# Down projection of a transformer block: another order of the products, other places for the weight blocks, and the last gate on VectorE

**Profiler page.** How to read it: one execution, slowest core, us unless ns; L and a number is a source line. 1 busy time by engine, 2 the same in 40 slices (tenths; PEclk the granted TensorE clock), 3 DMA queues, 4 the chain that set the end, 5 groups by cost and what they waited for, 6 DMA issues and landing times.

```text
span 2724.6 us, 40311 instructions
## 1 busy us (share of the span) xinstructions
PE 2631.8 (97%) x15228; PEld 2312.6 (85%) x15228; DVE 1936.7 (71%) x2798; ACT 1056.9 (39%) x1411; POOL 277.6 (10%) x275
## 2 busy tenths in 40 slices
PE   7999999999999999999999999999999979899897
PEld 6777888888888888888899999999999967777676
DVE  6878888833333477654678889888888866577667
ACT  5443333433333322222554444444444433333332
POOL 0000100100000111232000000000000010001134
PEclk9999999999999999999999999999999989999999
DMA  9967676533333477776344454454445584656752
GB/s 360 307 188 219 182 207 178 159 101 98 98 101 93 140 248 237 229 236 200 90 149 136 158 163 134 157 163 147 144 156 165 184 311 155 239 205 213 262 177 85
DMA packets 387002, 488.48 MB, mean 179 GB/s; under 512 B 19236, under 2 KB 314424, under 8 KB 386200
## 3 DMA queue, kind: packets, MB, share of 16 engines
q1 hardware_dynamic: 346896, 348.80, 40.9%
q0 software_dynamic: 34304, 131.48, 13.8%
q10 hardware_dynamic: 5640, 5.89, 0.6%
HBM read 416.37 MB, written 69.74 MB: 178 GB/s over the span
## 4 chain that ended last, share of the span: by engine, by line
PE 82%; DMA 6%; DVE 5%; issue 2%; ACT 1%; POOL 1%; SPq 1%; DVEq 0%; POOLq 0%; ACTq 0%
PE bank L784 12%; PE bank L786 12%; PE bank L785 12%; PE bank L1111 10%; PE bank L1114 10%; PE bank L1113 10%; PE bank L1177 3%; PE bank L1178 3%; PE bank L1179 3%; PE bank L865 2%; DMA ww<-in_w_ffn_out 2%; DMA y_tm<-y_t 1%; PE bank L949 1%; DVE lo_ring L2107 1%; DMA mov<-u_fm 1%
## 5 line engine op out<-in xcount | busy, mean ns | idle before, releaser
L1111 PE MATMUL bank<-mov,w_slot 128*128 128x256 f32 x2240 | 632.0, 282 | 0.8 <-ACT blocks L1530 0.8
L1114 PE MATMUL bank<-mov,w_slot 128*128 128x256 f32 x2240 | 631.6, 282 | 0.0
L1113 PE MATMUL bank<-mov,w_slot 128*128 128x256 f32 x2240 | 631.5, 282 | 0.0
L784 PE MATMUL bank<-h_hi,w_hi 128*128 128x512 f32 x1248 | 492.7, 395 | 0.0
L786 PE MATMUL bank<-h_hi,w_lo 128*128 128x512 f32 x1248 | 486.9, 390 | 0.0
L785 PE MATMUL bank<-h_lo,w_hi 128*128 128x512 f32 x1248 | 485.9, 389 | 0.0
L1659 DVE TENSOR_TENSOR w_lo<-w_raw,w_hi 128x1024 fp32r<-128x1024 f32 x188 | 233.6, 1243 | 304.9 <-ACT w_hi L1197 304.5
L1111 PEld LDWEIGHTS bank<-mov,w_slot 128*128 128x128 f32 x2240 | 426.9, 191 | 1.1 <-ACT blocks L1530 1.0
L1113 PEld LDWEIGHTS bank<-mov,w_slot 128*128 128x128 f32 x2240 | 427.2, 191 | 0.0
L1114 PEld LDWEIGHTS bank<-mov,w_slot 128*128 128x128 f32 x2240 | 426.9, 191 | 0.0
L1197 ACT ACTIVATE w_hi<-w_raw 128x1024 fp32r<-128x1024 f32 x188 | 199.0, 1060 | 487.7 <-PE bank L786 380.3
(11 more groups left out here) (296 smaller groups left out, 3915.4 us busy)
## 6 DMA issues: line engine op xcount, KB each, us to landing
w_raw<-in_w_ffn_in SPq DMA_DIRECT2D x352, 256.0 KB, 3.1
w_raw<-in_w_ada SPq DMA_DIRECT2D x128, 512.0 KB
u_fm<-u_stage POOLq DMA_DIRECT2D x22, 1792.0 KB, 8.4
w_raw<-in_w_in SPq DMA_DIRECT2D x128, 256.0 KB
w_raw<-in_w_in SPq DMA_DIRECT2D x60, 512.0 KB
ramp_w<-in_w_ada SPq DMA_DIRECT2D x24, 1024.0 KB, 13.0
w_raw<-in_w_out SPq DMA_DIRECT2D x32, 512.0 KB
mov<-u_fm POOLq DMA_DIRECT2D x7, 2048.0 KB, 10.6
```

Source lines behind the costliest of these rows:

```text
L784: nc.tensor.matmul(bank[b][:], lhsT=whi[:, cols], rhs=xh, start=first_k, stop=False)
L1111: nc.tensor.matmul(dst, lhsT=wh, rhs=xh, start=s == 0 and t == 0, stop=False, skip_group_check=True)
L1113: nc.tensor.matmul(dst, lhsT=wh, rhs=xl, start=False, stop=False, skip_group_check=True)
L1114: mm = nc.tensor.matmul(dst, lhsT=wl, rhs=xh, start=False, stop=last, skip_group_check=True)
```

**Starting point.**

| | before |
|---|---|
| median of three runs | 2728.28 us (2724.64 to 2728.41) |
| the profiled execution's own time | 2726.23 us |
| its span | 2724.6 us |
| PE busy / DVE busy / ACT busy / POOL busy | 2631.8 / 1936.7 / 1056.9 / 277.6 us |
| granted TensorE clock, mean over the run | 0.985 |
| DMA | 488.48 MB, mean 179 GB/s |

**Reference program.**

```python
x = x + gate1 * (merged @ w_out[l])
h2 = rms_norm(x, norm2_w[l]) * (1.0 + scale2) + shift2
g, u = jnp.split(h2 @ w_ffn_in[l], 2, axis=-1)
x = x + gate2 * ((jax.nn.silu(g) * u) @ w_ffn_out[l])
```

**Change tried.** The chunks have 6, 8 and 8 pairs instead of 8, 8 and 6. The product with block b22 comes fourth and that with b21 sixth; the other five keep their places. Block b21 (`ww` before) has no places of its own: it is loaded into `zw`, after b22's low half has been made there, with one place per step instead of two places in turn. Of u, the first chunk's blocks for the first three products are loaded first, and the blocks of the other four products later, in the order of the products. Of the three `y_t` tiles, one serves two of the four output parts and the others change between the other two. The residual has one buffer instead of two and is loaded from ScalarE's queue; TensorE transposes it into free banks as before, and VectorE adds it straight from there. VectorE also multiplies by gate2, in place of GpSimd, and ScalarE's copies of the transposed residual are gone.

```diff
-CHUNKS = (8, 8, 6)
+CHUNKS = (6, 8, 8)
...
-PRODUCTS = ((1, "b11", "a"), (3, "t", "c"), (5, "r", "a"), (2, "b21", "b"), (4, "q", "a"), (6, "b22", "c"), (0, "n", "a"))
+PRODUCTS = ((1, "b11", "a"), (3, "t", "c"), (5, "r", "a"), (6, "b22", "c"), (4, "q", "a"), (2, "b21", "b"), (0, "n", "a"))
+
+Y11, Y22, Y12, Y21 = range(4)
+ADDED = {0: Y11, 1: Y22, 2: Y12, 3: Y12, 4: Y22, 5: Y11, 6: Y21}
...
-        ww = [at(f"ww{d}", STORE + (32 + 2 * d) * T, 2 * S) for d in range(2)]
...
-        x2t = [at(f"x2t{d}", H + (46 + 2 * d) * T, 2 * S) for d in range(4)]
-        x2f = [at("x2f0", RAW + 6 * T, 2 * S), at("x2f1", WHI, 2 * S)]
+        x2f = at("x2f", STORE + 32 * T, 2 * S)
+        g2b = [at(f"g2b{d}", STORE + (34 + d) * T, S) for d in range(2)]
...
-            def load_b21(i, d):
-                m = S_BASE[i] + d
-                if m >= 2:
-                    before = (i, d - 2) if d >= 2 else (i - 1, GROUPS[i - 1][3] - 2 + d)
-                    sp.wait_ge(*formed(before[0], "n", before[1]))
-                elif m == 0:
-                    sp.wait_ge(u_stored, 16 * FG)
-                load_w(i, d, 1, 0, ww[m % 2], g_landed[m % 2])
+            def load_b21(i):
+                for d in range(GROUPS[i][3]):
+                    sp.wait_ge(lo_p, NV + step_no(i, 3, d) + 1)
+                    load_w(i, d, 1, 0, zw[d], x_landed[d])
...
+                for d in range(GROUPS[i][3]):
+                    if d not in new:
+                        sp.wait_ge(*formed(i - 1, "n", d))
+                    load_w(i, d, 1, 1, zw[d], x_landed[d])
...
             def turn_residual(i, e):
-                m = 4 * (i - NG + OG) + e
-                spare = PAIR_A[(i + 1) % 2]
-                if e == 0:
+                if e == Y12:
+                    pe.wait_ge(*evicted(i - 1, 5))
+                    if i > NG - OG:
+                        pe.wait_ge(gated, gated_no(i - 1, Y21))
+                elif e == Y22:
                     pe.wait_ge(*evicted(i - 1, 6))
+                elif e == Y11:
+                    pe.wait_ge(gated, gated_no(i, Y22))
                 else:
-                    pe.wait_ge(xt_copied, 2 * TB + m)
-                pe.wait_ge(xr_landed[m % 2], 16 * (D_I + m // 2 + 1))
+                    pe.wait_ge(*evicted(i, 5))
+                pe.wait_ge(*residual_got(i, e))
...
-                    if c > 0 and n == 0:
-                        pe.wait_ge(mov_landed[idx], 16 * (c + 1))
-                    if c == LAST_C and 2 <= idx < 6:
-                        turn_residual(i, idx - 2)
+                    if c > 0 and n == 0 or i == 0 and idx >= 3:
+                        pe.wait_ge(mov_landed[idx], 16 * (c + (2 if 3 <= idx < CHUNKS[0] else 1)))
                 if i == 0 and idx == 0:
                     pe.wait_ge(mov_landed[2 * d], 16)
                     pe.wait_ge(mov_landed[2 * d + 1], 16)
-                if i == 0 and idx == 1 and d == steps - 1:
-                    pe.wait_ge(mov_rest, 32)
...
-            def copy_residual(i, e):
...
+            def load_residual(i, e):
+                n = gated_no(i, e)
+                if n == 1:
+                    act.wait_ge(u_stored, 16 * FG)
+                else:
+                    act.wait_ge(x_turned, 4 * TB + n - 1)
+                k0 = (GROUPS[i][1] * 2 + Y_COLS[e]) * 4
+                act.dma_start(x2f[:].rearrange("p (k n) -> p k n", k=4),
+                              y_fm[k0:k0 + 4, :, TOKENS[e] * P:TOKENS[e] * P + HB].rearrange("k p n -> p k n")
+                              ).then_inc(residual_got(i, e)[0], 16)
...
+            def gate_2(i, e):
...
+                v.tensor_tensor(two(y_at(i, e)), two(y_at(i, e)), g2b[Y_COLS[e]][:, None, :].to_broadcast([P, 2, S]),
+                                ALU.mult).then_inc(gate_mul, 1)
+
+            def add_residual(i, e):
+                dve.wait_ge(gate_mul, gated_no(i, e))
+                dve.wait_ge(x_turned, 4 * TB + gated_no(i, e))
+                for t in range(2):
+                    b = (PAIR_B if e in (Y12, Y21) else PAIR_A[(i + 1) % 2])[t]
+                    op = v.tensor_tensor(tile(y_at(i, e), t), bank[b][:], tile(y_at(i, e), t), ALU.add)
+                op.then_inc(gated, 1)
...
-                if s < PAIRS - 1:
-                    pool.dma_start(dst, src).then_inc(mov_landed[s], 16)
-                else:
...
+                pool.dma_start(dst[:, 1:6:2], src[:, 1:6:2]).then_inc(mov_landed[s], 16)
...
-            for s in range(PAIRS):
+            for s in range(CHUNKS[0]):
                 load_first_mov(s)
                 if s == 3:
                     store_u(FG - 2)
+            pool.wait_ge(e_unit, NV + done_no(0, 0))
+            load_mov(0, 3)
+            load_mov(0, 4)
             store_u(FG - 1)
+            load_mov(0, 5)
+            load_mov(0, 6)
...
-            def scale_add(r):
...
-                nc.gpsimd.tensor_tensor(y, y, g2b[:, n0:n0 + S][:, None, :].to_broadcast([P, 2, S]), ALU.mult
-                                        ).then_inc(gate_mul, 1)
-                pool.wait_ge(xt_copied, 2 * TB + m + 1)
-                pool.wait_ge(gate_mul, gated_no(r))
-                nc.gpsimd.tensor_tensor(y, y, two(x2t[m % 4]), ALU.add).then_inc(gated, 1)
```

More of the change, by code:

```diff
@@ L100 @@
 NV = len(UNITS)
-assert sum(CHUNKS) == FG and CHUNKS[0] == PAIRS and all(n % 2 == 0 for n in CHUNKS)
-PRODUCTS = ((1, "b11", "a"), (3, "t", "c"), (5, "r", "a"), (2, "b21", "b"), (4, "q", "a"), (6, "b22", "c"), (0, "n", "a"))
+assert sum(CHUNKS) == FG and max(CHUNKS) == PAIRS and all(n % 2 == 0 for n in CHUNKS)
+PRODUCTS = ((1, "b11", "a"), (3, "t", "c"), (5, "r", "a"), (6, "b22", "c"), (4, "q", "a"), (2, "b21", "b"), (0, "n", "a"))
+Y11, Y22, Y12, Y21 = range(4)
+ADDED = {0: Y11, 1: Y22, 2: Y12, 3: Y12, 4: Y22, 5: Y11, 6: Y21}
+LAST_OF = {Y12: 3, Y22: 4, Y11: 5, Y21: 6}
 OG = D // (2 * S)
@@ L223, in build_block @@
         xw = [at(f"xw{d}", RAW + 2 * d * T, 2 * S) for d in range(4)]
-        yw = [at(f"yw{d}", FORGET + (4 + 2 * d) * T if d < 3 else WHI, 2 * S) for d in range(4)]
-        zw = [at(f"zw{d}", (WHI + 2 * T, WHI + 4 * T, STORE + 24 * T, STORE + 26 * T)[d], 2 * S) for d in range(4)]
-        ww = [at(f"ww{d}", STORE + (32 + 2 * d) * T, 2 * S) for d in range(2)]
+        yw = [at(f"yw{d}", FORGET + (4 + 2 * d) * T if d < 3 else STORE + 24 * T, 2 * S) for d in range(4)]
+        zw = [at(f"zw{d}", WHI + 2 * d * T if d < 3 else STORE + 26 * T, 2 * S) for d in range(4)]
         hi_ring = [at(f"hi_ring{d}", (WHI + 8 * T, WHI + 12 * T, FORGET)[d], 2 * S, F32R) for d in range(RING2)]
@@ L357, in build_block @@
         y_landed = [sem(f"y_landed{n}") for n in range(3)]
-        mov_rest, y_stored, g2_moved = sem("mov_rest"), [sem(f"y_stored{n}") for n in range(3)], sem("g2_moved")
+        y_stored, g2_out, g2_got = [sem(f"y_stored{n}") for n in range(3)], sem("g2_out"), sem("g2_got")
         gate_mul, gated, last_steps, out_stored = sem("gate_mul"), sem("gated"), sem("last_steps"), sem("out_stored")
@@ L505, in build_block @@
         FILL = (18, 4, 7, 0, 0)
-        TOKENS = (TB // 2, 0, TB // 2, 0)
-        Y_COLS = (0, 1, 1, 0)
+        TOKENS = {Y11: TB // 2, Y22: 0, Y12: TB // 2, Y21: 0}
+        Y_COLS = {Y11: 0, Y22: 1, Y12: 1, Y21: 0}
         PAIR_A, PAIR_B, PAIR_C = ((7, 0), (3, 2)), (5, 1), (6, 4)
@@ L521, in x_landed_2, with z_landed_2 @@
         def x_landed_2(i, d):
-            return e_raw[d], 32 * NV // RING + 16 * (i + 1)
+            before = sum(1 for g in GROUPS[:i] if g[3] > d)
+            return e_raw[d], 32 * NV // RING + 16 * (before + 1)
         def y_landed_2(i, d):
[L525 to L530, removed]
-            m = S_BASE[i] + d
-            return g_landed[m % 2], 32 * (G_N // 2) + 16 * (m // 2 + 1)
+            before = sum(1 for g in GROUPS[:i] if g[3] > d)
+            return raw_landed[d], 32 * ((D_U + 2 * D_N * D_I) // RING) + 16 * (before + 1)
+        def z_landed_2(i, d, half):
+            before = sum(1 for g in GROUPS[:i] if g[3] > d)
+            return x_landed[d], 16 * (2 * before + half + 2)
         def formed(i, what, d):
@@ L553, in evicted, with y_place, y_slot, y_at @@
             return ev_dve, 7 * (FG - PG) + 2 * (4 * first + 7 * (i - first) + idx + 1)
-        def y_place(r, dram):
-            i, e = divmod(r, 4)
+        def y_place(i, e, dram):
             n0 = (GROUPS[i][1] * 2 + Y_COLS[e]) * S
             return dram[TOKENS[e]:TOKENS[e] + 2, :, n0:n0 + S].rearrange("t p n -> p t n")
[L561 to L568, removed]
+        def y_slot(i, e):
+            if e in (Y12, Y21):
+                return 2, 2 * i + (e == Y21)
+            return (i + (e == Y22)) % 2, i
+        def y_at(i, e):
+            return y_t[y_slot(i, e)[0]]
+        def y_free(i, e):
+            slot, use = y_slot(i, e)
+            return y_stored[slot], 16 * use
+        def y_got(i, e):
+            slot, use = y_slot(i, e)
+            return y_landed[slot], 16 * (use - (2 * OG if slot == 2 else OG) + 1)
+        def gated_no(i, e):
```

(215 more changed lines are left out.)

56 lines of the change are left out of this document (23 added, 33 removed).

**Effect.** Run time went down by 2.4%.

| | before | after |
|---|---|---|
| median | 2726.88 us (2724.64 to 2728.41, 4 runs) | 2660.51 us (2657.33 to 2662.65, 4 runs) |
| ratio after / before | | 0.9756, 95% interval 0.9739 to 0.9773 |
| span of the profiled execution | 2724.6 us | 2661.1 us |
| granted TensorE clock, mean | 0.985 | 0.994 |

The change made the kernel 66 us faster (2726.88 - 2660.51); 55 were forecast, and the time lies within the range. The spans of the two profiles differ by 63.5 us, and all of it lies in the last stage. These are the stretches of the changed kernel that answer to the earlier trace rows (stretch, its length, then busy us and count of PE, PEld, DVE, ACT and POOL, PEclk, DMA share, GB/s). Its last matmul ends at 2656 us instead of 2713.

The account below looks back on a forecast made before the run. TensorE's own work, about 440 us, was taken to bound the 511 us down projection, the rest being waits. Gains of 58 us and 4 us of new waits gave 2728 - 58 + 4 = 2674, rounded to 2673; range 2650 to 2697.

Parts of the forecast that it names:

- Low halves: Down projection: with a place for every step of the fourth weight block, about 26 us of TensorE's waits come back.
- This allowance: Last stage: 4 us of new waits, from VectorE's added work delaying low halves and the short first chunk's fetch behind it.
- The start: Start of the last stage: smaller loads of u in the order of use save 9 of a 10.5 us wait.
- The residual: Last stage: the first residual, costing 11.6 us behind a store queue, gives back about 10 us when loaded early.
- The strongest way to slower: One residual buffer serves all eight turns; if the seven later turns each cost 11.6 us, the time is 2754 us.
- The tail: After the last matmul: without GpSimd, still busy there for 6.50 us, the tail loses 4 us.
- Busy time given back: Last stage: fewer gaps return about 9 of the 12 us by which TensorE's busy time exceeds the undisturbed pace.

**Why the prediction was right.**

The direction and the main cause were right. The kernel became 66 us faster chiefly because TensorE no longer waits for the low halves of the fourth weight block. Before, that block had two places; each was refilled only after a difference had been formed from it, so loads followed each other every 7.2 us while a step's matmuls take 2.8 us. TensorE waited 31.9 us in 14 waits for low halves, and the trace puts 26.3 us of it, in 10 waits, down to this block, which is the 26 us that the forecast named. With one place per step kept, and the chunks, the loading of u and the multiplications by gate2 put back as they were, all waits for low halves were 4.9 us (the order of products, the places of the result tiles and the residual's handling, without GpSimd's additions, stayed new), and the kernel still gained 56.1 us. With the fourth block's load made to wait again, in the changed kernel, for the difference formed two steps before, 59.7 us of the gain were lost. The two figures are not to be added: the second is too high for the old kernel, since in the new order the late loads hold up those behind them in their queue. How the 56.1 us divide between the block's places and the residual and tail was not timed by a kernel of its own; between the spans of the two profiles, 55.1 us apart, the trace shows 27.0 us less waiting for low halves (31.9 to 4.9), 16.0 less busy time, 6.6 less waiting for the residual (12.8 to 6.2), 6.5 less after the last matmul, and 1.4 more in the waits at the start and one of 0.5 us later (14.9 against 13.5). Whether the new order of products alone would help was not tested.

Term by term, forecast against what the traces show:

- **Low halves: 26 us back, 4 us of new waits allowed, so 22 net.** Measured 18.4 (31.9 to 13.5). The old waits went, 26.3 us of the fourth block and 5.6 us of others; the 13.5 us are new ones. The largest, 7.3 us, was named as a risk: with short groups at the start, u's second chunk of full size comes in beside the weight loads, and one of 512 KB took 13.39 us. This allowance, 4 us against 13.5 (of which 3.7 lie at the start), is the term furthest off; that 5.6 us more of old waits went than forecast hides part of it. Putting the chunks back to 8, 8 and 6 took 5.3 us off the changed kernel, 2655.18 us.
- **The start: 9 us.** Measured: 13.5 us of waits at the start are gone, 3.0 for u and 10.5 for which the profile shows no releaser, but which came back as 9.6 when u was loaded in whole pairs; 3.7 us of new waits stand in their place: 2.4 behind VectorE, which still forms the last blocks of u, and 1.3 through ScalarE, which sits idle for 6.5 us until a store of u has landed. Loading whole pairs again made the kernel 6.8 us slower, at 2667.28, so the order of loading is what pays.
- **The residual: 10 us.** Measured 8.6, from 12.8 to 4.2 us. The strongest way to slower, seven further waits of 11.6 us on the one buffer, did not come: one wait of 3.0 us was all that TensorE spent on its loads.
- **The tail: 4 us.** Measured 6.5, from 11.6 to 5.1. The forecast named GpSimd's 6.50 us of work there, and the trace bears it out: that work is gone, since the residual has been added when the last matmul ends, and VectorE's two last additions, which took 2816 ns each beside it, take 681, 4.3 us less in all. No run puts this work back; with the multiplications by gate2 on GpSimd again the time was 2660.25 us, no different, but there they are done before the last matmul ends.
- **Busy time given back: 9 us. Of the gains this is the one that was mis-sized most.** Measured 16.0, from 452.3 to 436.3 us. The forecast took the undisturbed pace from a stretch with 255 instructions in 60 us, 0.235 us each, but that stretch was granted a clock of 0.97. At a granted clock of 1.00 the changed kernel started 436 instructions in 100 us, 0.229 us each. Over 1,848 matmuls the difference is 11 us.

The terms as measured are 18.4 + 13.5 + 8.6 + 6.5 + 16.0 = 63.0, against 63.5 between the two spans; the forecast terms summed to 54. That is 2674 us; the 2673 on record is one less. The terms came out 9.0 us above their sum because three gains were larger than forecast, by 14.0 us together, while the low halves and the residual gave 5.0 us less; so errors of opposite sign in part cancelled.

The granted clock belongs to the price of a wait. TensorE's two levels are 1.2 and 2.4 GHz; the stage's mean was 0.94 of the higher one before, 0.98 after, and 0.94 again with the old wait put back. There the idle time grew by 39 us and the busy time by 17.

The multiplications added to VectorE cost nothing that can be measured: with them back on GpSimd the time was the same, 2660.25 us against 2660.51. Nor is the slowing of VectorE by GpSimd's arithmetic the main cause, though it is real: with gate2 on GpSimd eight differences took 1770 ns on average, two of them 3.4 us, and without it 1217. In the kernel before, an estimate from its trace puts some 8 us down to it: the 4.3 us in the tail, and 3.8 us of waits for low halves behind instructions of VectorE that took 3.4 to 4.1 us instead of 1.2. That part is not shown by a run, since GpSimd's additions were put back in none. The Trainium skill says of this, in "SBUF — State Buffer", section "Who interferes with whom", that a VectorE instruction with two SBUF inputs contends with a GpSimd instruction that reads SBUF. The trace agrees for these differences, both of whose inputs lie in SBUF, and additions with one input in a bank stayed at 0.68 us on average.

**What to carry to other kernels.**

A buffer that is refilled only after its last reader needs as many places as the chain load, convert, use, load again takes steps: here 7.2 us against 2.8 per step, and two places were not enough; one per step was, and three were not tried. Price a wait on TensorE's path with the slower clock behind it, and take the undisturbed pace from a stretch whose granted clock is 1.00. When several parts of a change are put in together, undo each alone: one of these cost 5 us, and one did nothing.

**What the runs showed that was not expected.**

A single wait in the queue of the weight loads cost more than the whole old arrangement: with it TensorE waited 54.4 us for low halves, 40.9 more than without it, against 31.9 us in the kernel before. Of the 40.9, 30.5 fall to the block that waits and 10.3 to the loads behind it in the same queue, one of which took 18.73 us there. The Trainium skill, in "DMA: Bandwidth & Descriptors", section "Queues, rings and completion order", says that each DMA engine takes turns between its queues packet by packet. The traces fit this without proving it: a weight load of 512 KB on one queue took 13.39 us where loads of 2 MB on another kept the DMA at 375 GB/s, and another 3.64 us in a quieter stretch of the kernel before.
